# Three kept experts in place of two, and both fetched results added on VectorE

## The chip, the cores and the metric

The kernel runs on one core of a Trainium2 chip. The metric is the device time of one execution in microseconds (us). The kernel before takes 659.53 us, the median of three runs (658.82 to 660.73).

## What is computed

One layer over 512 frames of 1024 floats: two gated mixers (forgetting attention and a multi-scale pool) are added to the residual `h`, and then a mixture of experts. Each token picks one group of four and two of the eight experts in it, so it has two choices out of 32 experts. Cut to what matters here:

```python
h = h + merged @ w_out                      # after the mixers
hn = rmsnorm(h)
for each of the 32 experts e (1024 -> 256 -> 1024), for the tokens t that chose it:
    y[t] += (silu(hn[t] @ w1[e]) * (hn[t] @ w3[e]) * combine[t, e]) @ w2[e]
out = h + y
```

## The kernel before, in words

**The expert stage.** Everything up to about 410 us of the span makes `h` and the routing tables. After that the 32 experts run one after another, each on at most CAP = 64 tokens. The token rows of the normalised `h` lie in HBM (`hn_rows`); GpSimd gathers an expert's rows with an indirect DMA (`xg`, L624). Partitions 0 to 63 hold the first half of each row's columns and 64 to 127 the second. TensorE turns the rows (`turn_rows`, L1730), multiplies them by w1 and w3 (`up_half`, L1748, two halves as the weights land), turns the hidden values (L1758) and multiplies by w2 (`down`, L1767) into bank 6 or 7 of PSUM. VectorE copies the gate column (`gcol`, L1313), multiplies the hidden values (L1316, L1317), copies them after the turn (`hhT`, L1319) and copies the next-but-one expert's turned rows (`x_ev`, L1302). ScalarE takes the sigmoid (`ex`, L923) and moves the result out of PSUM (`ye`, L930). The sigmoid of expert e waits for VectorE's copy of `gcol` for e: it waits on the counter `chain_e`, which that copy raises. GpSimd scatters `ye` to `y_rows` in HBM (L639), at row t for a token's first choice and row 512 + t for its second.

**The weights.** SyncE's queue loads 3 MB of weights per expert into a ring of seven buffers: four transfers of 512 KB (L509) and one of 1 MB (L512). One queue issues all of them in a fixed order, then the four tiles of `h2` (L566; `h` before the experts, read back from HBM), then, when the last scatters have landed (L568), the eight tiles of `yfin` (L572): for token tile i, `yfin[i][:, 0]` holds first choices and `yfin[i][:, 1]` second ones. Last it stores the output tiles (L576, L580).

**The kept experts.** The last LEFT = 2 experts (30 and 31; SENT = 30) are not scattered. Their result stays on chip, split in a high part (`yl..hi`, ScalarE, L938) and a low part (`yl..lo`, VectorE, L1326). `put[s]` is a 0/1 matrix that says which slot of expert SENT + s belongs to which token (L1338). `add_left` (L1792) multiplies `put` by the two parts and sums them in eight banks of PSUM, one per token tile i and half dh (`SUM_BANKS`). TensorE then adds `yfin[i][:, 1]` to the same banks, multiplied by the identity (L1823). VectorE adds `yfin[i][:, 0]` to `h2` (`first_result`, L1352) and then the banks (L1364), and the tile goes out.

**The order at the end, before.** TensorE: down(29), the second half of up(30), down(30), up(31), `add_left` of expert 30 for five banks, down(31), the rest of `add_left`, the identity products. VectorE: the steps of expert 30, its low part, the steps of expert 31, its low part, and only then the four `first_result` and the eight additions of banks. Both engines choose between two written-out branches by the fullest expert's count; the case that runs here is the first (`fullest < CAP + 1`).

Of the kernel before, what the change touches and what calls it, by code (L numbers as in the profile page):

```python
# [20 lines left out]
F32 = mybir.dt.float32  # L21
# [3 lines left out]
ALU = mybir.AluOpType  # L25
ACT = mybir.ActivationFunctionType
# [6 lines left out]
NT = SEQ // P  # L33
# [6 lines left out]
EXPERTS = NG * NE  # L40
# [82 lines left out]
def program(nc, x, meta_tokens, norm_mix_g, w_in, b_forget, q_norm_g, k_norm_g, w_up_attn, w_pool,  # L123
# [26 lines left out]
    ident = cst[:, C_ID:C_ID + P]  # L150
# [101 lines left out]
    h2 = sb("h2", [P, NT, D], 27)  # L252
# [74 lines left out]
    place_at = (17, 58)  # L327
# [96 lines left out]
    with nc.Block() as block:  # L424
# [3 lines left out]
        def _(sp):  # L428
# [126 lines left out]
            with sp.If(fullest > CAP):  # L555
# [5 lines left out]
                        load_later(blk * EXPERTS)  # L561

                sp.wait_ge(all_landed, 1)
            sp.wait_ge(up2_done, SENT - 2)
            for i in range(NT):
                sp.dma_start(h2[:, i, :], hn2_rows[2 * P * i:2 * P * (i + 1), :].rearrange("(p h) d -> p (h d)", h=2)).then_inc(ld_h2, 16)  # L566
            for b in range(ROWS):
                sp.wait_ge(sca[b], 16 * MOVED)  # L568
# [111 lines left out]
        def _(act):  # L680
# [254 lines left out]
            results(SENT, first=True)  # L935
            for s in range(LEFT):
                act.wait_ge(dn_done, SENT + s + 1)
                act.activation(yl[s][0][:, :], ps[6 + s][:, :], ACT.Copy).then_inc(left_hi, 1)  # L938
                if s < LEFT - 1:
                    sigmoid(SENT + s + 1, s + 1)  # L940
# [10 lines left out]
        def _(dve):  # L951
# [354 lines left out]
                x_ev(e0, 0)  # L1306
                x_ev(e0 + 1, 1)

            def hidden(experts, e0=0, kept=False):

                for e in experts:
                    b = e % 2
                    turn(dve.tensor_copy(gcol[b][:, :], gslot[:, e, :]))  # L1313
                    dve.wait_ge(e2_done, e0 + (e + 1))

                    turn(stt(hh[b][:, :], ps[2 + b][:, 0:P], gcol[b][:, 0:1], ex[b][:, :], ALU.mult, ALU.mult))  # L1316
                    tt(hh[b][:, :], hh[b][:, :], ps[2 + b][:, P:2 * P], ALU.mult).then_inc(hh_ok, 1)  # L1317
                    dve.wait_ge(ht_done, e0 + (e + 1))
                    dve.tensor_copy(hhT[b][:, :], ps[4 + b][:, 0:P]).then_inc(ht_ev, 1)  # L1319
                    if e + 2 < EXPERTS:  # L1320
                        x_ev(e0 + (e + 2), b)
                    if kept:

                        s = e - SENT
                        dve.wait_ge(left_hi, s + 1)
                        tt(yl[s][1][:, :], ps[6 + s][:, :], yl[s][0][:, :].bitcast(F32), ALU.subtract).then_inc(left_lo, 1)  # L1326

            x_ev(0, 0)

# [10 lines left out]
            ins.then_inc(put_ok, 1)  # L1340
# [24 lines left out]


            with dve.If(fullest > CAP):
                dve.wait_ge(left_lo, LEFT)
                for s in range(LEFT):
                    dve.wait_ge(sca[s], 16 * MOVED)  # L1370
                    tt(ye[s][:, :], yl[s][0][:, :].bitcast(F32), yl[s][1][:, :].bitcast(F32), ALU.add).then_inc(y_ev, 1)
# [19 lines left out]
                step = Chain(dve, chain_y)  # L1391
                for i in range(NT):
                    first_result(i, step)
                    dve.wait_ge(ld_y[i][1], 16)
                    tt(h2[:, i, :], h2[:, i, :], yfin[i][:, 1, :], ALU.add).then_inc(yf_ok, 2)

# [3 lines left out]
        def _(pe):  # L1400
# [388 lines left out]
            def add_left(s, n, i, dh, first=False):  # L1789

                rows = slice(CAP * dh, CAP * (dh + 1))
                return mm(ps[SUM_BANKS[i][dh]][:, :], put[s][rows, P * i:P * (i + 1)], yl[s][n][rows, :],  # L1792
                          start=first, stop=False)

            down(SENT)
            for h in range(2):
                up_half(SENT + 1, h)
            with pe.If(fullest < CAP + 1):
                pe.wait_ge(put_ok, 1)
                pe.wait_ge(left_lo, 1)  # L1800
                free = [(i, dh) for i in range(NT) for dh in range(2) if SUM_BANKS[i][dh] not in (3, 5, 7)]
                for n in range(2):
                    for i, dh in free:
                        add_left(0, n, i, dh, first=n == 0)
                down(SENT + 1)
                for i, dh in ((2, 1), (3, 0)):
                    for n in range(2):
                        add_left(0, n, i, dh, first=n == 0)
                pe.wait_ge(left_hi, LEFT)
                for i, dh in free + [(2, 1), (3, 0)]:  # L1810
                    add_left(1, 0, i, dh)
                pe.wait_ge(left_lo, LEFT)
                for s in range(LEFT):
                    for n in range(2):
                        add_left(s, n, 3, 1, first=s == 0 and n == 0)
                for i in range(NT):
                    for dh in range(2):
                        if (i, dh) != (3, 1):
                            add_left(1, 1, i, dh)
                for i in range(NT):  # L1820
                    pe.wait_ge(ld_y[i][1], 16)
                    for dh in range(2):
                        last = mm(ps[SUM_BANKS[i][dh]][:, :], ident, yfin[i][:, 1, 512 * dh:512 * (dh + 1)],  # L1823
                                  start=False, stop=True)
                    last.then_inc(sum_done, 1)

            with pe.If(fullest > CAP):
                down(SENT + 1)
# [28 lines left out]
```

## Time and profile before

| | us |
|---|---|
| median of three runs | 659.53 |
| the profiled execution, its own time | 662.11 |
| its span | 660.3 |
| TensorE busy | 606.9 |
| VectorE busy | 285.0 |
| ScalarE busy | 190.9 |
| GpSimd busy | 82.5 |

The profiled execution is one run: its time is 1.81 us above its span and 2.58 us above the median. Busy time of TensorE counts pipelined matmuls, so a busy TensorE is not one at its peak. An engine's share over the whole span says little about the end of the kernel: the tail after 620 us has its own limits and is read by itself.

### The profile page before, as it was taken

What the parts mean: (1) busy time and instruction counts of PE and PEld (TensorE: products, weight loads), DVE (VectorE), ACT (ScalarE), POOL (GpSimd) and SP (SyncE); (2) the same over time, 40 slices, a digit from 0 to 9 for tenths busy, and PEclk for the clock granted to TensorE, in tenths of its full rate; (3) what the DMA queues carried; (4) which work ended last, traced back from release to release, by engine and by line L of the source; (5) the groups of instructions that cost most, each with busy time, mean ns of one, the idle gap of its engine ahead of it and who ended that gap; (6) DMA issues with size and microseconds to landing.
All of it is one profiled execution on the core that took longest, in us unless ns stands there. A gap on an engine that the chain in (4) does not pass through costs nothing.

```text
span 660.3 us, 9126 instructions
## 1 busy us (share of the span) xinstructions
PE 606.9 (92%) x3498; PEld 417.2 (63%) x3498; DVE 285.0 (43%) x635; ACT 190.9 (29%) x348; POOL 82.5 (12%) x136
## 2 busy tenths in 40 slices
PE   4997999999999999989999997989999998878886
PEld 4983888876767767668888874545554554444442
DVE  4642144256566665667755156222222222211126
ACT  4341323224443444375435231111111111101110
POOL 1000000000000000000000002233333332222200
PEclk9998999999999999999999997999999998999999
DMA  8884580002322222403079967999999999999987
GB/s 255 193 214 113 118 298 0 0 1 64 97 64 74 86 64 87 169 32 103 25 263 412 410 244 267 402 407 406 406 407 408 406 408 406 408 408 407 406 326 306
DMA packets 64328, 157.91 MB, mean 239 GB/s; under 512 B 12948, under 2 KB 25876, under 8 KB 64288
## 3 DMA queue, kind: packets, MB, share of 16 engines
q1 hardware_dynamic: 58752, 147.07, 61.9%
q0 software_dynamic: 4960, 8.23, 3.4%
q10 hardware_dynamic: 576, 2.10, 0.8%
q8 instruction: 22, 0.36, 0.2%
q14 instruction: 18, 0.15, 0.1%
HBM read 149.14 MB, written 16.27 MB: 251 GB/s over the span
## 4 chain that ended last, share of the span: by engine, by line
PE 63%; DMA 20%; SPq 6%; DVE 3%; issue 3%; ACT 2%; POOL 1%; POOLq 0%; ACTq 0%; DVEq 0%
PE ps L1406 35%; DMA w<-in_w 11%; DMA xg<-hn_rows,ixg 6%; PE ps L1748 6%; PE ps L1767 5%; SPq L457 3%; DMA land_b<-in_w_in 3%; PE ps L1584 3%; PE ps L1512 2%; PE ps L1528 2%; PE ps L1730 2%; PE ps L1467 1%; SPq L509 1%; POOL y_rows L639 1%; PE ps L1639 1%
## 5 line engine op out<-in xcount | busy, mean ns | idle before, releaser
L1748 PE MATMUL ps<-w,xT 128*64 128x256 f32 x1024 | 121.2, 386 | 18.1 <-DMA w<-in_w 16.5
L1748 PEld LDWEIGHTS ps<-w,xT 128*64 128x64 f32 x1024 | 75.3, 138 | 70.0 <-issue 38.5
L1767 PE MATMUL ps<-w2s,hhT 128*64 128x512 f32 x256 | 63.2, 615 | 0.8 <-DVE hhT L1319 0.8
L930 ACT ACTIVATE ye<-ps 128x512 f32<-128x512 f32 x30 | 17.9, 597 | 153.8 <-PE ps L1767 153.8
L1316 DVE SCALAR_TENSOR_TENSOR hh<-ps,gcol,ex 128x128 f32<-128x128 f32 x32 | 11.2, 350 | 103.6 <-ACT ex L923 103.6
L639 POOL DMA_INDIRECT y_rows<-ye,ixs x30 | 30.8, 1026 | 24.7 <-POOL ixs L636 24.7
L624 POOL DMA_INDIRECT xg<-hn_rows,ixg x29 | 30.3, 1046 | 22.9 <-POOL ixg L621 22.9
L1767 PEld LDWEIGHTS ps<-w2s,hhT 128*64 128x64 f32 x256 | 15.9, 140 | 24.8 <-issue 20.5
L1302 DVE TENSOR_TENSOR xT<-ps,gain_x 128x512 f32<-128x512 f32 x32 | 22.1, 691 | 19.6 <-PE ps L1730 19.4
L1319 DVE COPY hhT<-ps 128x128 f32<-128x128 f32 x32 | 9.3, 291 | 48.4 <-PE ps L1758 48.4
L1730 PE MATMUL ps<-cst,xg 128*128 128x128 f32 x128 | 23.7, 312 | 6.6 <-DMA xg<-hn_rows,ixg 6.6
L783 ACT ACTIVATE probs<-sc,nmx 128x144 f32<-128x144 f32 (+3 forms) x32 | 18.1, 568 | 36.0 <-DVE nmx L1089 36.0
L1406 PE MATMUL ps<-hnT_hi,sta0hi 128*128 128x512 f32 x64 | 28.3, 442 | 0.0
L1406 PE MATMUL ps<-hnT_hi,sta1hi 128*128 128x512 f32 x64 | 26.3, 410 | 0.0
L923 ACT ACTIVATE ex<-ps,gcol 128x128 f32<-128x128 f32 x32 | 11.7, 367 | 47.7 <-PE ps L1748 36.8
L1406 PE MATMUL ps<-mov0hi,hnT_hi 128*128 128x512 f32 x64 | 25.4, 397 | 0.0
L1406 PE MATMUL ps<-mov0hi,hnT_lo 128*128 128x512 f32 x64 | 25.3, 395 | 0.0
L1406 PE MATMUL ps<-hnT_hi,sta1lo 128*128 128x512 f32 x64 | 25.3, 395 | 0.0
L1406 PE MATMUL ps<-mov0lo,hnT_hi 128*128 128x512 f32 x64 | 25.3, 395 | 0.0
L1406 PE MATMUL ps<-hnT_lo,sta0hi 128*128 128x512 f32 x64 | 25.2, 394 | 0.0
L1406 PE MATMUL ps<-hnT_hi,sta0lo 128*128 128x512 f32 x64 | 25.2, 394 | 0.0
L1406 PE MATMUL ps<-hnT_lo,sta1hi 128*128 128x512 f32 x64 | 25.2, 394 | 0.0
(295 smaller groups left out, 1157.1 us busy)
## 6 DMA issues: line engine op xcount, KB each, us to landing
w<-in_w SPq DMA_DIRECT2D x128, 512.0 KB, 15.7
w2s<-in_w SPq DMA_DIRECT2D x32, 1024.0 KB, 18.1
land_b<-in_w_in SPq DMA_DIRECT2D x4, 2048.0 KB, 18.7
land_s<-in_w_in SPq DMA_DIRECT2D x8, 1024.0 KB, 8.5
y_rows<-zero_rows SPq DMA_DIRECT2D x8, 512.0 KB, 7.0
land_e<-in_w_out SPq DMA_DIRECT2D x2, 2048.0 KB, 8.2
yfin<-y_rows SPq DMA_DIRECT2D x8, 512.0 KB, 8.2
nfb<-nf_rows SPq DMA_DIRECT2D x4, 528.0 KB, 4.1
```

The lines of the kernel that those rows point to most:

```text
L457: sp.dma_start(dst, src).then_inc(ld_small, 16)
L624: pool.indirect_dma_start(out=xg[b][:, :], out_offset=None, in_=hn2_rows, in_offset=bass.IndirectOffsetOnAxis(ap=ixg[b][:, 0:1], axis=0), ...
L639: pool.indirect_dma_start(out=y_rows, out_offset=bass.IndirectOffsetOnAxis(ap=ixs[b][:, 0:1], axis=0), in_=ye[b][:, :], in_offset=None, bo ...
L783: last = act.activation(probs[:, i % 2, a, 0:w], sc[:, a, 0:w], ACT.Exp, bias=nmx[:, a:a + 1], accum_out=rs[:, i % 2, a:a + 1])
L930: act.activation(ye[e % ROWS][:, :], ps[6 + e % 2][:, :], ACT.Copy).then_inc(y_ev, 1)
L1302: tt(xT[b][:, :].rearrange("p (c h t) -> p c h t", c=4, h=2), ps[b][:, :].rearrange("p (c h t) -> p c h t", c=4, h=2), bc(gain_x[:, :, :]. ...
L1406: last = mm(dst, held[u], moved[v], start=first and n == 0, stop=final and n == 2)
L1512: return mm(dst, QT[rows, P * i:P * (i + 1)], KT[rows, c0:c1], start=True, stop=True)
L1584: last = mm(ps[7][head, P * i:P * (i + 1)], held, moved, start=j == 0, stop=j == i + 1)
L1730: last = tp(ps[b][:, P * c:P * (c + 1)], xr[:, c, :], ident)
L1748: last = mm(ps[2 + b][CAP * fh:CAP * (fh + 1), 0:2 * P].rearrange("p (w f) -> p w f", w=2), held, w13[s][:, :, h, k:k + P], start=c == 0 a ...
L1767: last = mm(ps[6 + b][CAP * dh:CAP * (dh + 1), :], hhT[b][:, CAP * j:CAP * (j + 1)], w2s[s][:, j, 512 * dh:512 * (dh + 1)], start=j == 0, ...
```

## The change

LEFT goes from 2 to 3, so experts 29, 30 and 31 are kept and 28 is the last one scattered. A third `put` tile and a third pair `yl` are added; the third `put` is made after expert 28. The identity products are gone: VectorE adds both halves of `yfin[i]` to `h2` (`both_results`), at written places between the steps of the last experts. The load of `h2` still waits for the same count (28 = SENT - 2 before, EXPERTS - 4 now).

```diff
-LEFT = 2
+LEFT = 3
-MOVED = SENT // ROWS
+MOVED = [len(range(b, SENT, ROWS)) for b in range(ROWS)]
...
-            sp.wait_ge(up2_done, SENT - 2)
+            sp.wait_ge(up2_done, EXPERTS - 4)
...
-            def hidden(experts, e0=0, kept=False):
+            def hidden(experts, e0=0, kept=False, between=None):
 ...
                     dve.tensor_copy(hhT[b][:, :], ps[4 + b][:, 0:P]).then_inc(ht_ev, 1)
                     if e + 2 < EXPERTS:
                         x_ev(e0 + (e + 2), b)
+                    if between is not None:
+                        between()
                     if kept:
                         s = e - SENT
                         dve.wait_ge(left_hi, s + 1)
...
-            for s in range(LEFT):
+            for s in range(LEFT - 1):
+                placing(s)
...
             hidden(range(SENT))
-            hidden(range(SENT, EXPERTS), kept=True)
+            placing(LEFT - 1).then_inc(put_ok, 1)
...
-            def first_result(i, step):
+            def both_results(i):
                 dve.wait_ge(ld_h2, 2 * 16 * NT)
-                dve.wait_ge(ld_y[i][0], 16)
-                step(tt(h2[:, i, :], h2[:, i, :], yfin[i][:, 0, :], ALU.add))
+                for k in range(2):
+                    dve.wait_ge(ld_y[i][k], 16)
+                    ins = tt(h2[:, i, :], h2[:, i, :], yfin[i][:, k, :], ALU.add)
+                    step(ins)
 
             with dve.If(fullest < CAP + 1):
-                step = Chain(dve, chain_y)
-                for i in range(2):
-                    first_result(i, step)
+                turn.settle(SENT * EXPERT_STEPS)
+                hidden((SENT,), kept=True)
+                hidden((SENT + 1,), kept=True, between=lambda: both_results(0))
+                both_results(1)
+                hidden((SENT + 2,), kept=True, between=lambda: both_results(2))
+                both_results(3)
                 for i in range(NT):
-                    if i in (1, 2):
-                        first_result(i + 1, step)
                     dve.wait_ge(sum_done, i + 1)
...
-            down(SENT)
+            up_half(SENT + 1, 0)
+            down(SENT, turn=SENT + 2)
+            up_half(SENT + 1, 1)
+            down(SENT + 1)
             for h in range(2):
-                up_half(SENT + 1, h)
+                up_half(SENT + 2, h)
             with pe.If(fullest < CAP + 1):
                 pe.wait_ge(put_ok, 1)
+                early = [(i, dh) for i in range(2) for dh in range(2)]
+                late = [(2, 0), (2, 1), (3, 0)]
                 pe.wait_ge(left_lo, 1)
...
+                pe.wait_ge(left_lo, 2)
+                for n in range(2):
+                    for i, dh in early:
+                        add_left(1, n, i, dh)
+                for s in range(2):
+                    for n in range(2):
+                        add_left(s, n, 2, 0, first=s == 0 and n == 0)
+                down(SENT + 2, free=True)
...
-                for i in range(NT):
-                    pe.wait_ge(ld_y[i][1], 16)
-                    for dh in range(2):
-                        last = mm(ps[SUM_BANKS[i][dh]][:, :], ident, yfin[i][:, 1, 512 * dh:512 * (dh + 1)],
-                                  start=False, stop=True)
```

## Rows read from the trace of the kernel before

**Rows 1.** The page, part 4: shares of the chain that ended last.
```profile
PE 63%; DMA 20%; SPq 6%; DVE 3%; issue 3%; ACT 2%; POOL 1%; POOLq 0%; ACTq 0%; DVEq 0%
```

**Rows 2.** Chain of waits near the end: start us, us, what.
```profile
635.80 3.45 PE ps L1748 x32
...
644.11 2.59 PE ps L1792 x16
646.70 1.93 PE ps L1823 x4
```

**Rows 3.** Timeline: start us, us, engine line op out<-in xcount [idle before <-releaser].
```profile
610.75 2.27 PE L1767 MATMUL ps<-w2s,hhT 128*64 128x512 f32 x8
...
630.23 0.60 ACT L930 ACTIVATE ye<-ps 128x512 f32<-128x512 f32 x1 [7.99 <-PE ps L1767]
...
631.95 0.37 ACT L923 ACTIVATE ex<-ps,gcol 128x128 f32<-128x128 f32 x1 [1.13 <-PE ps L1748]
...
633.52 0.29 DVE L1319 COPY hhT<-ps 128x128 f32<-128x128 f32 x1 [0.42 <-PE ps L1758]
...
639.30 0.37 ACT L923 ACTIVATE ex<-ps,gcol 128x128 f32<-128x128 f32 x1 [2.86 <-PE ps L1748]
...
641.13 0.29 DVE L1319 COPY hhT<-ps 128x128 f32<-128x128 f32 x1 [0.69 <-PE ps L1758]
...
644.09 0.69 DVE L1326 TENSOR_TENSOR yl1lo<-ps,yl1hi 128x512 fp32r<-128x512 f32 x1 [2.67 <-ACT yl1hi L938]
...
645.18 2.48 DVE L1352 TENSOR_TENSOR h<-h,yfin 128x1024 f32<-128x1024 f32 x2 [0.40 <-issue]
...
653.63 2.48 DVE L1364 TENSOR_TENSOR h<-h,ps 128x512 f32<-128x512 f32 x4
```

**Rows 4.** Timeline of the DMA issues and the gate column, same columns.
```profile
618.88 0.16 DVE L1313 COPY gcol<-gslot 128x2 f32<-128x2 f32 x1
...
621.88 0.37 ACT L923 ACTIVATE ex<-ps,gcol 128x128 f32<-128x128 f32 x1 [1.13 <-PE ps L1748]
621.94 1.03 POOL L639 DMA_INDIRECT y_rows<-ye,ixs  x1 [0.82 <-POOL ixs L636]
...
622.44 4.90 SPq L566 DMA_DIRECT2D h<-hn_rows  x4
...
632.02 1.00 POOL L639 DMA_INDIRECT y_rows<-ye,ixs  x1 [0.82 <-POOL ixs L636]
...
638.33 4.01 SPq L572 DMA_DIRECT2D yfin<-y_rows  x8
```

**Rows 5.** By line: four L639; the last L566; first and last L572; last L580.
```profile
DMA to landing us min/median/max: 6.0/6.1/6.2
...
DMA to landing us min/median/max: 16.3/16.3/16.3
...
DMA to landing us min/median/max: 5.4/5.4/5.4
...
L572 SPq DMA_DIRECT2D yfin<-y_rows x1: 457/457/457, 641.9 to 641.9; - x1
...
DMA to landing us min/median/max: 10.7/10.7/10.7
...
L580 SPq DMA_DIRECT2D out<-h x1: 443/443/443, 656.1 to 656.1; - x1
...
DMA to landing us min/median/max: 3.8/3.8/3.8
```

**Rows 6.** Stretches: us, busy PE PEld DVE ACT POOL, PEclk, DMA share, GB/s.
```profile
625.00:627.00 2.00, 2.00 (x11) 1.01 (x8) 0.00 (x0) 0.00 (x0) 0.00 (x0) 0.53 1.02 402
631.00:636.00 5.00, 3.37 (x23) 1.35 (x21) 0.93 (x3) 0.52 (x2) 1.18 (x2) 1.00 0.82 328
636.00:640.00 4.00, 4.00 (x40) 2.55 (x35) 1.00 (x3) 0.81 (x2) 0.00 (x0) 1.00 0.53 204
```

**Rows 7.** The `put` line over the whole span: duration ns min/median/max, first and last start.
```profile
L1338 DVE TENSOR_SCALAR put<-cst,left_row x8: 277/278/400, 410.4 to 411.7; 128x128 fp32r<-128x128 f32 x8
```

More of the change, by code:

```diff
@@ L326, in program @@
     left_row = held("left_row", [P, LEFT])
-    place_at = (17, 58)
+    place_at = (17, 58, 147.75)
     put = [sb(f"put{s}", [P, SEQ], place_at[s], F32R) for s in range(LEFT)]
@@ L567, in _ @@
             for b in range(ROWS):
-                sp.wait_ge(sca[b], 16 * MOVED)
+                sp.wait_ge(sca[b], 16 * MOVED[b])
             for i in range(NT):
@@ L937, in _ @@
                 act.wait_ge(dn_done, SENT + s + 1)
-                act.activation(yl[s][0][:, :], ps[6 + s][:, :], ACT.Copy).then_inc(left_hi, 1)
+                act.activation(yl[s][0][:, :], ps[6 + (SENT + s) % 2][:, :], ACT.Copy).then_inc(left_hi, 1)
                 if s < LEFT - 1:
-                    sigmoid(SENT + s + 1, s + 1)
+                    sigmoid(SENT + s + 1, (SENT + s + 1) % 2)
             act.wait_ge(cnt_ok, 1)
@@ L1335, in _, with placing @@
             link(dve.tensor_copy(left_row[:, :], idx[:, 0, SENT:EXPERTS]))
-            for s in range(LEFT):
+            def placing(s):
                 for i in range(NT):
@@ L1339, in _ @@
                              ALU.add, ALU.is_equal)
-            ins.then_inc(put_ok, 1)
+                return ins
+            for s in range(LEFT - 1):
+                placing(s)
             x_ev(1, 1)
@@ L1367, in _ @@
             with dve.If(fullest > CAP):
+                turn.settle(SENT * EXPERT_STEPS)
+                hidden(range(SENT, EXPERTS), kept=True)
                 dve.wait_ge(left_lo, LEFT)
                 for s in range(LEFT):
-                    dve.wait_ge(sca[s], 16 * MOVED)
-                    tt(ye[s][:, :], yl[s][0][:, :].bitcast(F32), yl[s][1][:, :].bitcast(F32), ALU.add).then_inc(y_ev, 1)
+                    b = (SENT + s) % ROWS
+                    dve.wait_ge(sca[b], 16 * MOVED[b])
+                    tt(ye[b][:, :], yl[s][0][:, :].bitcast(F32), yl[s][1][:, :].bitcast(F32), ALU.add).then_inc(y_ev, 1)
                 with dve.Fori(1, BLOCKS) as blk:
@@ L1390, in _ @@
                         hidden(range(EXPERTS), blk * EXPERTS)
-                step = Chain(dve, chain_y)
+                step.settle(0)
                 for i in range(NT):
-                    first_result(i, step)
-                    dve.wait_ge(ld_y[i][1], 16)
-                    tt(h2[:, i, :], h2[:, i, :], yfin[i][:, 1, :], ALU.add).then_inc(yf_ok, 2)
+                    both_results(i)
+                    dve.sem_inc(yf_ok, 2)
         @block.tensor
@@ L1787, in _, with add_left @@
             fullest = pe.value_load(cmaxi[0:1, 0:1], min_val=0, max_val=SEQ)
-            def add_left(s, n, i, dh, first=False):
+            def add_left(s, n, i, dh, first=False, final=False):
                 rows = slice(CAP * dh, CAP * (dh + 1))
                 return mm(ps[SUM_BANKS[i][dh]][:, :], put[s][rows, P * i:P * (i + 1)], yl[s][n][rows, :],
-                          start=first, stop=False)
-            down(SENT)
+                          start=first, stop=final)
+            up_half(SENT + 1, 0)
@@ L1796, in _ @@
+            down(SENT, turn=SENT + 2)
+            up_half(SENT + 1, 1)
+            down(SENT + 1)
             for h in range(2):
-                up_half(SENT + 1, h)
+                up_half(SENT + 2, h)
             with pe.If(fullest < CAP + 1):
                 pe.wait_ge(put_ok, 1)
+                early = [(i, dh) for i in range(2) for dh in range(2)]
+                late = [(2, 0), (2, 1), (3, 0)]
                 pe.wait_ge(left_lo, 1)
-                free = [(i, dh) for i in range(NT) for dh in range(2) if SUM_BANKS[i][dh] not in (3, 5, 7)]
@@ L1802, in _ @@
                 for n in range(2):
-                    for i, dh in free:
+                    for i, dh in early:
                         add_left(0, n, i, dh, first=n == 0)
-                down(SENT + 1)
-                for i, dh in ((2, 1), (3, 0)):
-                    for n in range(2):
-                        add_left(0, n, i, dh, first=n == 0)
+                pe.wait_ge(left_lo, 2)
+                for n in range(2):
+                    for i, dh in early:
+                        add_left(1, n, i, dh)
@@ L1809, in _ @@
+                for s in range(2):
+                    for n in range(2):
+                        add_left(s, n, 2, 0, first=s == 0 and n == 0)
+                down(SENT + 2, free=True)
+                for i, dh in late[1:]:
+                    for s in range(2):
+                        for n in range(2):
+                            add_left(s, n, i, dh, first=s == 0 and n == 0)
                 pe.wait_ge(left_hi, LEFT)
-                for i, dh in free + [(2, 1), (3, 0)]:
-                    add_left(1, 0, i, dh)
+                for i, dh in early + late:
+                    add_left(2, 0, i, dh)
@@ L1812, in _ @@
                 pe.wait_ge(left_lo, LEFT)
-                for s in range(LEFT):
-                    for n in range(2):
-                        add_left(s, n, 3, 1, first=s == 0 and n == 0)
                 for i in range(NT):
                     for dh in range(2):
-                        if (i, dh) != (3, 1):
-                            add_left(1, 1, i, dh)
-                for i in range(NT):
-                    pe.wait_ge(ld_y[i][1], 16)
-                    for dh in range(2):
-                        last = mm(ps[SUM_BANKS[i][dh]][:, :], ident, yfin[i][:, 1, 512 * dh:512 * (dh + 1)],
-                                  start=False, stop=True)
+                        if (i, dh) == (3, 1):
+                            for s in range(2):
+                                for n in range(2):
+                                    add_left(s, n, i, dh, first=s == 0 and n == 0)
+                            add_left(2, 0, i, dh)
@@ L1825, in _ @@
+                        last = add_left(2, 1, i, dh, final=True)
                     last.then_inc(sum_done, 1)
             with pe.If(fullest > CAP):
-                down(SENT + 1)
+                pe.wait_ge(left_lo, 1)
+                down(SENT + 2, free=True)
                 with pe.Fori(1, BLOCKS) as blk:
```

3 lines of the change are left out of this document (2 added, 1 removed).

## The prediction

> **What bounds the kernel now.** I read the shares of the chain first, then the chain in order, then the timeline of the last 40 us, then single DMA issues with their landings, and last the DMA share of short stretches. The shares [rows 1] say that TensorE and the DMA carry the span: during the experts the weights arrive at the rate of the DMA. The change leaves all of that alone; it touches the tail. There the chain [rows 2] is TensorE from up(31) at 635.80, through down(31) and `add_left`, into the identity products at 646.70; from 648.7 on it is VectorE, which ends at 653.63 + 2.48 = 656.11 [rows 3]. The last half tile is issued at 656.1 and lands 3.8 later [rows 5]; the span ends at 660.3, so 4.2 us follow VectorE's last addition.
>
> The reader should see a second thing, the arrival of what VectorE adds. SyncE issues the `yfin` loads at 638.33, just after expert 29's scatter, issued at 632.02, has landed (6.2 later) [rows 4, 5]. The last `h2` tile was issued at 626.3 (a quarter before the end of a group that starts at 622.44 and takes 4.90) and took 16.3: it landed at 642.6. The first `yfin` lands at 638.33 + 5.4 = 643.7, the eighth at 641.9 + 10.7 = 652.6 [rows 5]. So eight tiles of 512 KB land 1.27 us apart (8.9 / 7), and the first one 1.1 us behind the last `h2` tile. That is the pace of a queue that never ran dry on its slowest part. Yet the DMA share is only 0.82 from 631 to 636 and 0.53 from 636 to 640 [rows 6]: some of the 16 engines had finished and idled, while the slowest had work until 642.6. A transfer has landed only when the slowest engine has done its part.
>
> **The change part by part.** All sums are made in the profiled execution (span 660.3, own time 662.11, 2.58 above the median); I carry the difference to the median of 659.53.
>
> *The fetch.* With expert 28 the last scattered, the last scatter is the one issued at 621.94; it lands 6.1 later, at 628.0 [rows 4, 5]. The `yfin` loads then follow the `h2` loads (end of issue 627.3) at once, 10.3 us earlier than now. I take almost nothing of that for their landing: the slowest engine was busy from the weights through `h2` to the eighth `yfin`, and an earlier issue only queues behind the same work. One scatter of expert 29 goes away; its bytes lay in the same queues between 632.0 and 638.2; at most they were worth one tile of pace, 1.3, at least nothing, and I take 0.6. First `yfin` at 643.1, then one each 1.27: 644.4, 645.7, 646.9, 648.2, 649.5, 650.7, 652.0. The other bound: if the engines shared the work evenly, the idle shares (0.18 x 5 + 0.47 x 4 = 2.8 us) would be regained and the first would land at 640.3.
>
> The Trainium skill (DMA: Bandwidth & Descriptors, "Latency and other measured facts") says that engines 7 and 15 are usually slower than the rest; a transfer spread over all 16 would then be paced by them. The shares of rows 6 agree with uneven engines, though no row here says which. The same page gives a fixed cost of about 2 us for a transfer; if only that counted, the early issue would be worth its whole 10.3 us. The first `yfin` took 5.4 behind a queue that was nearly empty and the last 10.7, so the trace sides with the queue.
>
> *VectorE's order.* This is the step that I think decides. Expert 31's gate column (`gcol`) is copied by VectorE, and ScalarE's sigmoid of expert 31 waits for it. Today VectorE does it right after expert 30's low part, long before up(31) is done, and the sigmoid starts at 639.30, released by TensorE. After the change VectorE first does `both_results(0)`, the low part of expert 30, and `both_results(1)`; each waits for DMA. VectorE gets to the first wait after `hhT` of expert 30, at 633.8 [rows 3], and stands there until 643.1. Behind the waiting instruction are the low part of expert 30 (TensorE waits for it), `gcol` of 31, hence ScalarE's sigmoid, the hidden values of 31, and down(31). The steps, an addition of 1024 columns being 1.24 (2.48 for two), a low part 0.69, an addition of a bank 0.62 (2.48 for four) [rows 3]:
> - both_results(0): 643.1 + 1.24 = 644.4; 644.4 + 1.24 = 645.7.
> - low part of 30: 646.4. both_results(1): tiles landed at 645.7 and 646.9, so 646.4 + 2.48 = 648.9. gcol, 0.16: 649.1.
> - From the sigmoid's start to `hhT` of 31 is 641.13 - 639.30 = 1.83, and to the start of its low part 644.09 - 639.30 = 4.79. So `hhT` 650.9 to 651.2, low part at 653.9 with a fast TensorE.
> - both_results(2) in between: 651.2 to 653.7, hidden behind down(31).
> - low part of 31: 654.6; both_results(3): 657.1; eight banks at 0.62: 662.0. TensorE's last 16 `add_left`, 2.59 when run together [rows 2], are over before 657.1 and cost nothing: VectorE's own additions hide them.
> - plus 4.2: 666.2, that is +5.9.
>
> *TensorE's clock.* TensorE ends up(31) and eight `add_left` at about 640.6 and then waits for the low part of expert 30 until 646.4: 5.8 us with nothing to do. After the short DMA waits of today the granted clock is 0.53 of 2.4 GHz, near 1.2 GHz, from 625 to 627 [rows 6], and a down took 2.27 where 1.94 is the fast time. The twelve `add_left` at 646.4 warm it or run at half: 12 x 0.16 = 1.9 fast, 3.9 at half, both over before hh of 31 at 650.5. For down(31) and its turn I take +0.3 (the 2.27 row); bounds are 0 and +2.1 (all at half). Forecast +6.2.
>
> The Trainium skill (TensorE: Matmul & The Clock Gate, "HAM oscillation") says that waits of the array for data drop its clock and that the cost is paid in the bursts after. The 0.53 above agrees. By full half-speed bursts the sum would be +8.0.
>
> *What is removed.* 16 identity products (4 of them in 1.93, the rest paced by landings) leave TensorE; they overlapped VectorE's additions and waits. In their place VectorE gets four more additions, 4 x 1.24 = 5.0. After the eighth `yfin` (652.0) even an ideal order needs one addition and two banks, 2.5, and the kernel now ends at 656.1 on VectorE: the most that removing them could win is 1.6.
>
> *Edits that I cost at nothing.* The third `put`: four instructions of 0.28 [rows 7] plus the branch, 1.1 + about 0.4, between 618.9 and 621.88, when the sigmoid of expert 29 asks for its `gcol` [rows 4]; uncovered it would cost up to the 1.5, and expert 29 then has 4 us of slack. The low part of 29: ScalarE's move ends at 630.83, the low part at 631.5, `gcol` of 30 at 631.7, the sigmoid wants it at 631.95 [rows 3]; a margin of 0.25, price if it fails a few tenths, and then swallowed by VectorE's wait. The order in TensorE's list up to up(31) is the same as before, with the register load now under the DMA wait. SyncE's and GpSimd's later work is only earlier. None has a gain.
>
> **The rivals.**
> - *Faster: the early issue is an early landing.* If `yfin` landed 5.4 us after an issue at 628.0, at 633.5, VectorE would add tiles 0 and 1 while TensorE runs up(31). Low part of 30 at 637.1, both_results(1) 639.6, sigmoid of 31 at 639.8 (+0.5 on today), its low part 644.6 to 645.3, both_results(3) 647.7, banks 652.7, end 656.9: -3.4, so 656.1. It decides from a first landing before 636.9, since each us later costs one. For it: the DMA share of 0.53 before 640. Against: `both_results` also waits for all of `h2`, which landed at 642.6.
> - *Evenly shared DMA.* First landing at 640.3: 2.8 less than the forecast, +3.4, so 662.9. For it: the idle share. Against: the 1.27 pace right behind `h2`.
> - *The clock stays down* through down(31): +8.0, so 667.5. For it: 5.8 us of idling; against: the twelve products in between.
> - *No change:* a mix in which the landings come 6 us early. Nothing in the rows makes one.
>
> **How the numbers follow.** 659.53 + 6.2 = 665.7. Chances: forecast 0.78 (its own range 664 to 667), clock down 0.07, even sharing 0.09, early landing 0.04, no change 0.02. 0.3% of this kernel is 2 us, about what a measurement can tell. Faster 0.04, same 0.03, slower 0.93. The range reaches from the even sharing (662.9, less half a us of spread) to the slow clock and a spread of the same size: 662.4 to 668.2.
>
> **What would show it.** In the profile after: `yfin` issues near 628 with landings 15 us or more later; VectorE idle from 634 to about 643 with a DMA (`h2` or `yfin`) as releaser; the sigmoid of expert 31 near 649 in place of 639.30; TensorE idle about 640 to 646 and 649 to 650; low clock behind it; both_results(3) and all eight banks at the end without a gap; span near 666.5. Wrong if the first addition starts before 640, or if the sigmoid of 31 does not wait for VectorE.

## The result and the profile after

The changed kernel takes 669.76 us, the median of four runs (666.95 to 670.55), against 660.13 for the kernel before (658.82 to 661.1). The ratio is 1.0131, with a 95% interval of 1.0105 to 1.0158: slower by 7 to 10 us. In a later series, beside other kernels, the same changed kernel came out at 1.0096 (1.0063 to 1.013). Both say slower; the size depends on the series by some 2 us, and is below 2% in both.

The first 400 us of the span, which the change leaves as they are, differ by several us from one execution to the next. VectorE's copy of `left_row`, ahead of expert 0, starts at 410.17 in the profile of before, at 409.70 in that of after, and between 405.39 and 412.79 in the experiments. So I compare profiles from one mark, the first `h2` issue (622.44 before [rows 4], 622.67 after), and call **tail** the time from there to the end of the span. Before: 660.3 - 622.44 = 37.9. After: 668.6 - 622.67 = 45.9, so +8.1. The mark is set by the weight stream and by TensorE at expert 27, both outside the change.

The page of after, head and parts 1 and 4:

```profile
span 668.6 us, 9134 instructions
...
PE 605.1 (90%) x3498; PEld 417.9 (62%) x3498; DVE 291.2 (44%) x644; ACT 191.0 (29%) x348; POOL 81.5 (12%) x134
...
PE 60%; DMA 22%; SPq 6%; DVE 4%; issue 3%; ACT 2%; POOL 2%; POOLq 0%; DVEq 0%; ACTq 0%
```

The shares hardly move against [rows 1]; a tail of 40 us does not show there. The chain of waits of after shows it (start us, us, what):

```profile
630.22 13.32 DMA yfin<-y_rows
...
643.63 1.24 DVE h L1359
...
648.01 1.24 DVE h L1359
...
649.27 0.18 DVE gcol L1313
...
649.53 0.38 ACT ex L923
...
651.24 0.30 DVE hhT L1319
...
651.58 3.45 PE ps L1778 x8
655.03 3.89 PE ps L1803 x27
```

Where before the chain ran on TensorE through up(31) [rows 2], it now passes from a DMA through VectorE's additions (L1359) to `gcol`, the sigmoid (`ex`) and only then to down(31) (L1778). The waits of after in the same stretch (engine line, waited for: us in total, times, longest):

```profile
ACT ex L923 <- DVE gcol L1313: 14.4, 1, 14.4
DVE h L1359 <- DMA yfin<-y_rows: 11.1, 1, 11.1
...
PE ps L1803 <- DVE yl1lo L1328: 7.8, 1, 7.8
```

Three engines stand behind one fetched tile. VectorE waits 11.1 for it, ScalarE 14.4 for the gate column behind it, TensorE 7.8 for the low part of expert 30. The timeline of after (columns as in [rows 3]):

```profile
630.22 7.79 SPq L572 DMA_DIRECT2D yfin<-y_rows  x8
...
643.63 2.48 DVE L1359 TENSOR_TENSOR h<-h,yfin 128x1024 f32<-128x1024 f32 x2 [11.14 <-DMA yfin<-y_rows]
...
649.53 0.37 ACT L923 ACTIVATE ex<-ps,gcol 128x128 f32<-128x128 f32 x1 [14.40 <-DVE gcol L1313]
...
655.78 0.69 DVE L1328 TENSOR_TENSOR yl2lo<-ps,yl2hi 128x512 fp32r<-128x512 f32 x1 [1.86 <-ACT yl2hi L938]
...
656.39 2.48 DVE L1359 TENSOR_TENSOR h<-h,yfin 128x1024 f32<-128x1024 f32 x2
...
658.90 4.87 DVE L1373 TENSOR_TENSOR h<-h,ps 128x512 f32<-128x512 f32 x8
```

The sigmoid of expert 31 starts at 649.53; before it was 639.30 [rows 3]. Stretches of after (columns as in [rows 6]) show what TensorE's clock did:

```profile
640.00:647.00 7.00, 0.10 (x2) 0.10 (x2) 3.30 (x4) 0.00 (x0) 0.00 (x0) 0.57 0.82 332
647.00:651.50 4.50, 4.15 (x13) 2.55 (x13) 3.27 (x7) 0.37 (x1) 0.00 (x0) 0.50 0.33 136
651.50:655.00 3.50, 3.42 (x10) 0.81 (x10) 2.38 (x3) 0.00 (x0) 0.00 (x0) 0.55 0.01 2
```

TensorE is idle in the first, and the granted clock (the column behind POOL) is 0.50 in the second, the lower level of 1.2 GHz, and hardly more while down(31) runs.

### The profile page after: what moved, and what is told of

The parts are those of the page before. It is cut to its first block, busy times and chain, and to the rows that moved or that the text cites. A ratio compares the mean times of both kernels' runs of the same rounds, so it can differ in the third digit from the quotient of the medians.

```text
span 668.6 us, 9134 instructions
## 1 busy us (share of the span) xinstructions
PE 605.1 (90%) x3498; PEld 417.9 (62%) x3498; DVE 291.2 (44%) x644; ACT 191.0 (29%) x348; POOL 81.5 (12%) x134
## 4 chain that ended last, share of the span: by engine, by line
PE 60%; DMA 22%; SPq 6%; DVE 4%; issue 3%; ACT 2%; POOL 2%; POOLq 0%; DVEq 0%; ACTq 0%
PE ps L1417 35%; DMA w<-in_w 8%; DMA xg<-hn_rows,ixg 8%; PE ps L1778 5%; PE ps L1759 4%; DMA land_b<-in_w_in 3%; SPq L457 3%; PE ps L1595 3%; PE ps L1523 2%; DMA yfin<-y_rows 2%; PE ps L1539 2%; PE ps L1741 2%; PE ps L1478 1%; POOL y_rows L639 1%; DMA y_rows<-ye,ixs 1%
## 5 line engine op out<-in xcount | busy, mean ns | idle before, releaser
L1778 PE MATMUL ps<-w2s,hhT 128*64 128x512 f32 x256 | 64.7, 628 | 0.8 <-DVE hhT L1319 0.8
L639 POOL DMA_INDIRECT y_rows<-ye,ixs x29 | 29.8, 1028 | 23.9 <-POOL ixs L636 23.9
L1778 PEld LDWEIGHTS ps<-w2s,hhT 128*64 128x64 f32 x256 | 16.2, 142 | 25.3 <-issue 20.8
L1417 PE MATMUL ps<-hnT_hi,sta1hi 128*128 128x512 f32 x64 | 26.3, 411 | 0.0
```

The lines of the kernel that those rows point to most:

```text
L639: pool.indirect_dma_start(out=y_rows, out_offset=bass.IndirectOffsetOnAxis(ap=ixs[b][:, 0:1], axis=0), in_=ye[b][:, :], in_offset=None, bo ...
L1417: last = mm(dst, held[u], moved[v], start=first and n == 0, stop=final and n == 2)
L1778: last = mm(ps[6 + b][CAP * dh:CAP * (dh + 1), :], hhT[b][:, CAP * j:CAP * (j + 1)], w2s[s][:, j, 512 * dh:512 * (dh + 1)], start=j == 0, ...
```

## Experiments

All times in this section are tails as defined above, with the ratio of measured times to the kernel before and its 95% interval. A tail is that of one profiled execution. VectorE's end is counted from the same mark, since what follows it varies (last part of this section).

**1. VectorE's order.** All steps of expert 31 ahead of the fetched results.

```diff
-                hidden((SENT + 1,), kept=True, between=lambda: both_results(0))
-                both_results(1)
-                hidden((SENT + 2,), kept=True, between=lambda: both_results(2))
-                both_results(3)
+                hidden((SENT + 1,), kept=True)
+                hidden((SENT + 2,), kept=True)
+                for i in range(NT):
+                    both_results(i)
```

> The changed kernel, but VectorE does all steps of experts 30 and 31 (with their low parts) ahead of both_results(0) to (3). Theory A (VectorE's order is what costs): the gate column of 31 no longer stands behind the fetched results, so the sigmoid of 31 starts near 638 in place of 649.5, down(31) runs at the fast clock in about 1.94, and eight additions follow at the pace of the landings from 643.6 to 653.6, then eight banks, 4.9, and 4.5 behind: span about 663, which is 5.6 less than the changed kernel and 2.7 more than the kernel before. Rival (VectorE's extra additions alone cost it, the order is nothing): span stays within 1 us of 668.6.

Measured: tail 665.8 - 624.67 = 41.1, which is 4.8 less than after; ratio 1.0100 (1.0065 to 1.0134). The timeline of this kernel:

```profile
639.98 0.37 ACT L923 ACTIVATE ex<-ps,gcol 128x128 f32<-128x128 f32 x1 [2.86 <-PE ps L1759]
...
643.52 1.94 PE L1778 MATMUL ps<-w2s,hhT 128*64 128x512 f32 x8 [0.39 <-DVE hhT L1319]
...
646.74 10.04 DVE L1359 TENSOR_TENSOR h<-h,yfin 128x1024 f32<-128x1024 f32 x8
...
656.81 4.87 DVE L1373 TENSOR_TENSOR h<-h,ps 128x512 f32<-128x512 f32 x8
```

The sigmoid is released by TensorE again, down(31) takes 1.94, and VectorE then works 14.9 us without a gap. The expectation missed by about 1 us: VectorE begins its additions only after the low part of 31, at 646.74, and not at the first landing. A variant starts them beside down(31):

```diff
-                hidden((SENT + 1,), kept=True, between=lambda: both_results(0))
-                both_results(1)
-                hidden((SENT + 2,), kept=True, between=lambda: both_results(2))
-                both_results(3)
+                hidden((SENT + 1,), kept=True)
...
+                hidden((SENT + 2,), kept=True, between=lambda: both_results(0))
+                for i in range(1, NT):
+                    both_results(i)
```

> The changed kernel with one thing moved: all steps of expert 30 and those of 31 up to hhT come ahead of the first fetched result; both_results(0) then stands beside down(31), and (1) to (3) follow the low part of 31. Theory (the gate column of 31 behind the fetched results is the cost, and the eight additions bound the rest): from the first landing at 20.9 behind the first h2 issue, 8 x 1.25 + 0.69 + 4.87 of VectorE and 4.4 behind it: 40.9 us. Rival (order counts for nothing, the additions for all): 45 or more.

Its last lines on VectorE:

```profile
640.44 1.23 DVE L1359 TENSOR_TENSOR h<-h,yfin 128x1024 f32<-128x1024 f32 x1 [2.23 <-DMA yfin<-y_rows]
...
651.47 4.87 DVE L1375 TENSOR_TENSOR h<-h,ps 128x512 f32<-128x512 f32 x8
```

Measured: tail 41.4, ratio 1.0062 (1.0040 to 1.0083), against 46.5 and 1.0096 for the changed kernel in the same series. Theory held within 0.5; VectorE's end is at 36.9 as in the first variant (37.0). By the medians the gain is 3.8 us (664.81 against 668.65), less than the 5.1 between the two tails. It is the best of the forms run that keep three experts and add both choices on VectorE, and still slower than before.

**2. Is the early fetch an early landing?** The `yfin` issue is held until up(31) is done.

```diff
                 sp.wait_ge(sca[b], 16 * MOVED[b])
+            sp.wait_ge(up2_done, EXPERTS)
             for i in range(NT):
```

> The changed kernel, with the issue of the yfin loads held until up(31) is done (near 638, as in the kernel before) instead of 630.2. Theory (the slowest of the DMA engines is never idle, so the early issue is worth nothing): the first yfin lands at 643.5 to 644 as before, and the time stays within 0.3% of the changed kernel. Rival (the issue decides): all landings and with them the end come several us later, up to 7.7.

Timeline of this kernel:

```profile
618.24 4.88 SPq L566 DMA_DIRECT2D h<-hn_rows  x4
...
633.59 4.17 SPq L573 DMA_DIRECT2D yfin<-y_rows  x8
...
639.00 2.49 DVE L1360 TENSOR_TENSOR h<-h,yfin 128x1024 f32<-128x1024 f32 x2 [10.96 <-DMA yfin<-y_rows]
```

The issue comes 15.3 behind the mark in place of 7.6 (630.22 - 622.67), and the first addition, released by the landing, starts at 20.8 in place of 21.0. Issued 7.8 us later, landed at the same time; tail 46.2 against 45.9, ratio 1.0155 (1.0100 to 1.0211). The last of the eight tiles lands 29.5 behind the mark in after and 29.6 here. Stretches of after and of this kernel, columns as in [rows 6]; they begin 13.3 and 11.4 us behind the mark, and the second ends at its `yfin` issue:

```profile
636.00:640.00 4.00, 3.08 (x26) 1.70 (x22) 0.00 (x0) 0.00 (x0) 0.00 (x0) 1.00 1.03 408
...
629.60:633.60 4.00, 4.00 (x37) 2.34 (x34) 0.00 (x0) 0.60 (x1) 0.00 (x0) 1.00 0.60 247
```

With the issue early the DMA is full there, with the issue late its share is 0.60, and the landings are the same. The counterpart takes bytes away ahead of `yfin`: GpSimd fills `h2` with zeros and nothing is loaded into it.

```diff
-            for i in range(NT):
-                sp.dma_start(h2[:, i, :], hn2_rows[2 * P * i:2 * P * (i + 1), :].rearrange("(p h) d -> p (h d)", h=2)).then_inc(ld_h2, 16)
...
+            pool.wait_ge(up2_done, EXPERTS - 4)
+            pool.memset(h2[:, :, :], 0.0).then_inc(zeroed, 1)
...
-                dve.wait_ge(ld_h2, 2 * 16 * NT)
+                dve.wait_ge(zeroed, 4)
```

> The changed kernel without the four h2 loads ahead of yfin (2 MB); GpSimd fills h2 with zeros instead, so the residual is left out of the result. Theory (landings are set by the bytes ahead in the queue, 1.27 us per 512 KB): the first yfin lands 5.1 us earlier, near 638.5, although its issue does not move by as much, and the end comes about 5 us earlier: span about 663.5. Rival (landing is issue plus a fixed delay, or the scatter decides): the first landing follows the issue alone, 13.3 us behind it, and the span stays within 1 us.

With no `h2` issue as a mark I count from `hhT` of expert 30: the first addition comes 11.4 behind it in after (643.63 - 632.20) and 6.3 here (634.61 - 628.35), 5.2 earlier where four tiles at 1.27 make 5.1. The end comes 30.5 behind it in place of 36.4, and the ratio is 1.0037 (1.0008 to 1.0066). So here the landing follows the bytes ahead in the queue, and not the issue. The end gained 0.8 more than the landing; down(31) took 2.49 here, and TensorE had waited 2.7 for the low part of expert 30 and not 7.8. That the slowest engine never runs dry is inferred from this; the trace shows no single DMA engine.

**3. The clock.** Filler products of the identity into a bank that is free, ahead of TensorE's wait. The first attempt had 17 of them.

```diff
                         add_left(0, n, i, dh, first=n == 0)
+                for _ in range(17):
+                    mm(ps[5][:, :], ident, cst[:, 0:512], start=True, stop=True)
                 pe.wait_ge(left_lo, 2)
```

> The changed kernel with 17 products of the identity (128x512, into a free bank) on TensorE ahead of its wait for the low part of expert 30, so that it idles about 1 us instead of 8. Theory (the clock is the term that the forecast sized too small): granted clock near 1.0 from 647 to 655, down(31) about 1.94 in place of 3.45, its turn 0.33 in place of 0.47, span 1.7 less than the changed kernel, about 667. Rival (the clock costs nothing at the end, VectorE's own work hides it): span unchanged within 0.5 us.

Tail 50.3, ratio 1.0197 (1.0141 to 1.0252): I had taken the price of a product from the recorded rows, of which there are two for each product, so 17 cost 14.6 us and not 7.3. TensorE was busy almost without a pause up to down(31), the granted clock was 1.00 and down(31) took 1.94; but the filler itself held up the turn of expert 31, so this tail does not tell what the clock costs. With 8:

> The changed kernel with 8 products of the identity (128x512, 0.85 us each as the run with 17 showed, 6.9 together) on TensorE ahead of its wait for the low part of expert 30, where it idled 7.8 to 8.3 us. With 17 the filler was far longer than the wait. Theory (the clock is the term that was sized too small): down(31) takes 1.94 in place of 3.45, its turn 0.33 in place of 0.47, and from the first h2 issue to the end it takes 44.2 us in place of 45.9. Rival (VectorE's work hides the slow TensorE): 45.9 within 0.5.

Tail 46.5, ratio 1.0148 (1.0118 to 1.0179), no gain; the expectation missed. Stretches of this kernel, columns as in [rows 6]:

```profile
649.00:650.00 1.00, 0.57 (x3) 0.14 (x1) 0.40 (x3) 0.37 (x1) 0.00 (x0) 1.00 0.27 111
650.00:651.00 1.00, 0.33 (x1) 0.14 (x1) 0.54 (x3) 0.00 (x0) 0.00 (x0) 1.00 0.13 53
651.00:652.00 1.00, 0.69 (x2) 0.29 (x4) 1.00 (x2) 0.00 (x0) 0.00 (x0) 0.63 0.04 16
652.00:653.00 1.00, 1.00 (x4) 0.24 (x2) 0.97 (x2) 0.00 (x0) 0.00 (x0) 0.50 0.00 0
```

The long wait was filled, but TensorE still had little to do from 649.6 to 651.3, and the clock fell to 0.50 just as down(31) began; it took 3.59. So a second filler of two products went ahead of the turn of expert 31:

```diff
                         add_left(s, n, 2, 0, first=s == 0 and n == 0)
+                for _ in range(2):
+                    mm(ps[5][:, :], ident, cst[:, 0:512], start=True, stop=True)
                 down(SENT + 2, free=True)
```

> The changed kernel with 8 filler products (6.9 us) ahead of the wait for the low part of expert 30, and 2 more (1.7 us) ahead of the turn of expert 31. With the 8 alone TensorE paused from 649.6 to 650.6, the granted clock fell to 0.50 right after, and down(31) took 3.59. Theory (the low clock of down(31) is the term that was sized too small, and idling before it brings it): with no gap left, down(31) takes 1.94, the turn of 31 starts up to 0.4 later, and it ends 1.1 to 1.5 us earlier: 44.6 from the first h2 issue. Rival (VectorE hides down(31)): 46 to 46.5.

Timeline of this kernel:

```profile
645.47 0.37 ACT L923 ACTIVATE ex<-ps,gcol 128x128 f32<-128x128 f32 x1 [12.81 <-DVE gcol L1313]
...
647.76 0.29 DVE L1319 COPY hhT<-ps 128x128 f32<-128x128 f32 x1 [1.16 <-PE ps L1769]
...
648.11 1.94 PE L1778 MATMUL ps<-w2s,hhT 128*64 128x512 f32 x8 [0.38 <-DVE hhT L1319]
...
650.79 0.69 DVE L1328 TENSOR_TENSOR yl2lo<-ps,yl2hi 128x512 fp32r<-128x512 f32 x1 [0.35 <-ACT yl2hi L938]
...
653.91 4.87 DVE L1373 TENSOR_TENSOR h<-h,ps 128x512 f32<-128x512 f32 x8
```

and a stretch of it, columns as in [rows 6]:

```profile
648.00:651.00 3.00, 2.89 (x16) 1.37 (x18) 2.62 (x4) 0.60 (x1) 0.00 (x0) 1.00 0.00 0
```

down(31) takes 1.94 at a clock of 1.00, and VectorE waits 0.35 for its result in place of 1.86. VectorE's end is at 40.2 (653.91 + 4.87 - 618.58), against 41.1 in after and 41.4 in the changed kernel of the same series, whose down(31) took 3.68. The tail is 44.8 (expected 44.6) against 46.5. The filler itself costs time: from the sigmoid's start to `hhT` of 31 it takes 2.29 (647.76 - 645.47), in after 1.71. Without that 0.6 the low clock costs 1.5 to 1.8 us of this tail. In measured time the difference is within the noise (1.0099, 1.0068 to 1.0129, against 1.0096), so this price rests on single profiles.

**4. Which part of the change costs what.** Two experts kept as before, but all additions on VectorE:

```diff
-                for i in range(2):
+                for i in range(NT):
                     first_result(i, step)
+                    dve.wait_ge(ld_y[i][1], 16)
+                    step(tt(h2[:, i, :], h2[:, i, :], yfin[i][:, 1, :], ALU.add))
                 for i in range(NT):
-                    if i in (1, 2):
-                        first_result(i + 1, step)
                     dve.wait_ge(sum_done, i + 1)
...
-                            add_left(1, 1, i, dh)
-                for i in range(NT):
-                    pe.wait_ge(ld_y[i][1], 16)
-                    for dh in range(2):
-                        last = mm(ps[SUM_BANKS[i][dh]][:, :], ident, yfin[i][:, 1, 512 * dh:512 * (dh + 1)],
-                                  start=False, stop=True)
+                            last = add_left(1, 1, i, dh, final=True)
```

> The kernel before (two experts kept), but VectorE adds both choices after the steps of the last expert and TensorE has no identity products. Theory (VectorE is the bound of the tail, so each addition moved there lengthens it): eight additions of 1.24 and eight of 0.62 from 645.2 on, end of VectorE near 660, 4 us later than before: 42 us from the first h2 issue, time about 664. Rival (VectorE has room beside the landings): within 1 us of before.

Tail 41.0, ratio 1.0071 (1.0045 to 1.0098): +3.1, where about 4 was expected. VectorE starts at the first landing, 21.4 behind the mark (642.06 - 620.62), where its first addition in before comes at 22.7, and ends at 36.8 in place of 33.7. The timeline:

```profile
642.06 1.22 DVE L1352 TENSOR_TENSOR h<-h,yfin 128x1024 f32<-128x1024 f32 x1 [0.66 <-DMA yfin<-y_rows]
...
652.51 4.87 DVE L1364 TENSOR_TENSOR h<-h,ps 128x512 f32<-128x512 f32 x8
```

Three experts kept, but the sum as before (VectorE adds first choices at the end, TensorE second ones):

```diff
+                def first_result(i):
+                    dve.wait_ge(ld_h2, 2 * 16 * NT)
+                    dve.wait_ge(ld_y[i][0], 16)
+                    step(tt(h2[:, i, :], h2[:, i, :], yfin[i][:, 0, :], ALU.add))
...
+                for i in range(NT):
+                    for k in (1,):
+                        pe.wait_ge(ld_y[i][k], 16)
+                        for dh in range(2):
+                            last = mm(ps[SUM_BANKS[i][dh]][:, :], ident, yfin[i][:, k, 512 * dh:512 * (dh + 1)],
+                                      start=False, stop=k == 1)
```

> Three experts kept as in the changed kernel, but the sum as before: VectorE does all steps of experts 29 to 31 first, then adds first choices, and TensorE adds second choices by identity products. Theory (keeping a third expert is harmless by itself, and worth next to nothing since the landings don't move): from the first h2 issue to the end 37.6 us, the kernel before took 37.9; ratio to before 0.997 to 1.003. Rival (the third kept expert itself costs: twelve add_left ahead of down(31), the third put): 1 to 3 us more than before.

Tail 39.8, ratio 1.0033 (1.0014 to 1.0052): +2.0, and the expectation missed; the rival was right. The timeline:

```profile
639.07 0.33 PE L1776 MATMUL ps<-cst,hh 128*128 128x128 f32 x1
...
645.51 7.13 PE L1855 MATMUL ps<-yfin,cst 128*128 128x512 f32 x16
...
647.61 1.28 DVE L1380 TENSOR_TENSOR h<-h,ps 128x512 f32<-128x512 f32 x2 [2.13 <-PE ps L1855]
```

TensorE begins the identity products 26.3 behind the mark; before it was 24.2 (646.63 - 622.44). VectorE now waits 2.13 for them. To see whether the third expert's `add_left` is the cause, they were left out, and with them that expert's result:

```diff
-                    for i, dh in early:
-                        add_left(0, n, i, dh, first=n == 0)
...
-                        add_left(1, n, i, dh)
+                        add_left(1, n, i, dh, first=n == 0)
```

> Three experts kept and the sum as before (identity products for the second choices), but the sixteen add_left products of expert 29 are left out, so its result is missing. With them this kernel took 39.84 from the first h2 issue, 2.0 more than the kernel before, and its identity products began 2.1 later. Theory (what a third kept expert costs is its add_left on TensorE, which is the bound between up(31) and the identity products): 37.9 within 0.3, as the kernel before. Rival (something else of the third kept expert, the third put or VectorE's third low part): 39.5 or more.

Timeline of this kernel:

```profile
646.90 7.38 PE L1849 MATMUL ps<-yfin,cst 128*128 128x512 f32 x16
...
653.91 2.48 DVE L1380 TENSOR_TENSOR h<-h,ps 128x512 f32<-128x512 f32 x4
```

The identity products begin at 24.3 and VectorE ends at 33.8 (656.39 - 622.63); before it ended at 33.7. Ratio 0.9999 (0.9977 to 1.0020). So sixteen `add_left` products cost the 2.0 us of this form, where TensorE's identity products stand behind them. The tail as a whole, 38.9, was 1 us over the expectation; that is the stretch behind VectorE (below).

The opposite placement, both choices on TensorE:

```diff
-                hidden((SENT + 1,), kept=True, between=lambda: both_results(0))
-                both_results(1)
-                hidden((SENT + 2,), kept=True, between=lambda: both_results(2))
-                both_results(3)
+                hidden((SENT + 1,), kept=True)
+                hidden((SENT + 2,), kept=True)
+                dve.wait_ge(ld_h2, 2 * 16 * NT)
...
-                        last = add_left(2, 1, i, dh, final=True)
+                        add_left(2, 1, i, dh)
+                for i in range(NT):
+                    for k in (0, 1):
+                        pe.wait_ge(ld_y[i][k], 16)
+                        for dh in range(2):
+                            last = mm(ps[SUM_BANKS[i][dh]][:, :], ident, yfin[i][:, k, 512 * dh:512 * (dh + 1)],
+                                      start=False, stop=k == 1)
```

> Three experts kept, and the opposite placement: TensorE adds both choices by identity products, VectorE only the banks. A tile of one choice costs TensorE about 1.72 (1.93 for one in the kernel before), more than the 1.27 between landings, so TensorE would be late: 8 x 1.72 = 13.8 from about 22.5 us behind the first h2 issue, then two banks 1.24 and 4.2: 41.8, that is +3.9 on before. Rival (TensorE keeps pace with the landings and ends right behind the last, at 30.2 + 1.9): 37.5, no slower than before.

Tail 44.5, ratio 1.0102 (1.0068 to 1.0136): the theory was right that TensorE is late, and 2.7 too low, since the products began at 26.3 behind the mark and not 22.5, behind all of `add_left`; the stretch behind VectorE's last addition, 2.9 in place of 4.2, took a part of that back. The timeline:

```profile
646.03 14.00 PE L1847 MATMUL ps<-yfin,cst 128*128 128x512 f32 x32
...
660.07 1.28 DVE L1372 TENSOR_TENSOR h<-h,ps 128x512 f32<-128x512 f32 x2 [2.15 <-PE ps L1847]
```

A tile of one choice costs TensorE 1.75 us (14.0 / 8) and VectorE 1.24, and lands each 1.27. Neither engine can take all eight beside its other work, so the split of the kernel before is the best of those run.

**5. The changed kernel again,** as a yardstick:

> The changed kernel once more, beside the others of this call. From the first h2 issue to the end 45.5 to 46.5 us; time 8 to 10 us above the kernel before. It is the yardstick for the three below, since the first 400 us of the span differ by several us from one execution to the next.

Tail 46.5; time 668.65, 7.9 above the kernel before of that series. down(31) of this profile:

```profile
649.54 3.68 PE L1778 MATMUL ps<-w2s,hhT 128*64 128x512 f32 x8 [0.38 <-DVE hhT L1319]
```

**The sum.** VectorE's end, counted from the mark:

| kernel | VectorE's end | step |
|---|---|---|
| before | 33.7 | |
| third expert kept, without its `add_left` | 33.8 | +0.1 |
| third expert kept, sum as before | 35.7 | +2.0 `add_left` on TensorE |
| third expert kept, both choices on VectorE, after expert 31 | 37.0 | +1.3 additions moved |
| changed kernel with fillers | 40.2 | +3.2 order (the filler's own 0.6 in it) |
| changed kernel | 41.1 and 41.4 | +0.9 to +1.2 clock |

How the first 3.3 us divide depends on what is changed first. With two experts kept, moving the additions to VectorE costs 3.1 (36.8), and the third kept expert then only 0.2 more (37.0). So the cost of `add_left` and that of the additions hide each other and do not add up; only their sum belongs to the changed kernel. The order and the clock behind it make the other 4.1 to 4.4.

What follows VectorE's last addition took 4.2 before, 4.8 and 5.1 in the two profiles of after, but also 5.1 in the kernel without `add_left` of 29, which stores as before, and 4.1 in the first order variant, which stores as after. The extremes are 5.4 (eight fillers) and 2.9 (both choices on TensorE, where the tiles were finished 3.4 us apart). No run tells what sets it; it stays open, and up to 1 us of a profile's tail may be that.

## Why the prediction was wrong

The direction and the mechanism came out as forecast, the size did not: 665.7 and a range up to 668.2 were given, 669.76 was measured.

- *The landing.* Forecast 643.1 for the first `yfin`, 20.7 behind the mark; in the profile 630.22 + 13.32 = 643.54, which is 20.9. The step that an earlier issue is worth nothing held, shown by experiment 2. The issue itself was forecast 5.6 behind the mark and came at 7.6 (at 6.0 in the second profile of after), without effect.
- *VectorE's order.* Forecast for the sigmoid of 31: 649.1 (26.7 behind the mark); measured 649.53 (26.9). The row of the forecast that decides was right.
- *TensorE's clock.* This is the term that was mis-sized. I took +0.3 for down(31), from a row whose stretch had begun to recover, with a bound of +2.1. It took 3.45 in place of 1.94 and its turn 0.47 in place of 0.33: +1.65, and 3.68 in the second profile. I also held that the twelve `add_left` at 646.4 might warm the engine. TensorE idled 7.8 us ahead of them, not 5.8; the stretch from 647.0 to 651.5 shows 0.50 right through them, and the filler experiment shows the fall even after a full stretch, when TensorE had little to do for 1.7 us ahead of down(31).
- *Behind VectorE.* Taken as 4.2; it was 4.8 here. Not explained.
- *The identity products.* I wrote of 16; the program has eight, and the trace records each twice. The sum went by the time of a tile and was not touched.
- *What I left at nothing.* That a third kept expert costs TensorE sixteen more `add_left` did not enter the sum as a cost. Where VectorE makes all additions that is right, with the order mended too: its end is at 36.8 with two kept experts and at 37.0 with three. It is a cost of 2.0 us where the sum stays as before. The third `put` (0.87 us of VectorE) and the low part of 29 were taken at nothing and cost nothing: the sigmoids of 29 and 30 were released by TensorE as before.
- *The sum in the profile.* +8.1 against +6.2. From the start of the sigmoid of 31 to that of its low part the forecast had 4.79 + 0.3, and it took 6.25 (655.78 - 649.53): that is +1.2, nearly all of it the clock. The end behind VectorE gave +0.6 and the landing +0.2.
- *From the profile to the number.* With the profile's +8.1 the forecast would have been 667.6, inside the range. Of the 4.1 us between 665.7 and 669.76 these terms explain 2.0; 0.6 is that the kernel before itself came out at 660.13 and not 659.53, and 1.5 is that the medians lie 9.6 apart where the profiles lie 8.1 apart. No run explains that part; in the second series the medians lie 7.9 apart. The range left half a us beside the slow clock, less than the medians of one kernel differ between series (669.76 and 668.65), so it was too narrow by itself.

The rival "the clock stays down" (+8.0, 0.07) is the one that came closest; it deserved more than that, since its own condition, 5.8 us of idling, was part of my forecast. That its sum met the profile's +8.1 is luck in part: it took 2.1 for the clock, where 1.5 was measured (6.25 - 4.79), and the longer end made up for the rest. The Trainium skill (TensorE: Matmul & The Clock Gate, "HAM oscillation") says that the array pays for waits in the work after them, and the 0.50 in the rows of after agrees. The rival "early landing" fell by experiment 2, and so did "even sharing", which wanted a first landing 2.8 us earlier.

## What to carry to other kernels

Before work is put between the steps of a pipeline, look at what stands behind it on the same engine: here one wait for a DMA held the gate column of the last expert, and with it three engines. An earlier issue need not be an earlier landing: here 7.8 us of issue moved it by 0.2, and 2 MB less ahead in the queue by 5.2. So look at the spacing of the landings, which showed a full queue, and not at the mean DMA share, which did not. When a forecast holds an idle TensorE, price the burst behind it at the lower clock, and count it in full where it ends on the path.

## What the runs showed of the hardware that I had not expected

- Eight filler products, busy from 640.4 to 647.5, did not protect the next burst but one: with a clock of 1.00 until 651, little to do between 649.6 and 651.3 was followed by 0.50 at 652. With the gap filled as well it stayed at 1.00.
- A product of the identity with 128x512 floats costs TensorE 0.86 to 0.88 us at the upper clock (32 records in 14.00 for sixteen products), against 1.24 us on VectorE for 128x1024. For a tile of 1024 columns VectorE is the faster adder.
- The DMA share was 0.53 from 636 to 640 in before [rows 6], where `yfin` is issued at 638.33. In after it was 1.03 in the same stretch, and the first tile landed 20.9 behind the mark in place of 21.3, the last 29.5 in place of 30.2.
